# Gated convolution block on eight cores: w_o scaled by VectorE in eight parts, four Silu result buffers, gate biases loaded later

### Which function is being tuned?

```
shift1, scale1, gate1, shift2, scale2, gate2 = split(silu(c) @ w_ada + b_ada)
h  = layernorm(x) * (1 + scale1) + shift1
a_val, a_gate, b_gb, b_gc, b_x, g_a, g_b = split(h @ w_in + b_in)
u  = causal_depthwise_conv31(a_val * sigmoid(a_gate)) + conv_a_b
u  = silu(layernorm(u, ln_a_g, ln_a_b));        y_a = u @ w_a_out + b_a_out
v  = b_gb * causal_depthwise_conv3(b_gc * b_x); y_b = v @ w_b_out
merged = sigmoid(g_a) * y_a + sigmoid(g_b) * y_b
x  = layernorm(alpha * x + (1 + gate1) * (merged @ w_o + b_o), ln1_g, ln1_b)
h  = layernorm(x) * (1 + scale2) + shift2
x  = layernorm(alpha * x + (1 + gate2) * (relu(h @ w_up + b_up)**2 @ w_down + b_down), ln2_g, ln2_b)
```

### What was edited?

VectorE multiplies w_o by g1b in eight parts of 128x1024, one after each of the last eight units of `gbs` of block 1; GpSimd no longer does. The Silu pieces have four result buffers: two lie where `cbf`, `csq` were, two where `wt` was. The wait for the copies moves from ScalarE to the merge on VectorE, whose `tb` now shares memory with the first two. In block 1, Silu pieces 12 to 15 go one to a unit over units 0 to 3 of `gbs` (before: two and two over units 0 and 1). The two gate biases, 512 KB each, are loaded by SyncE after the relayout copies of the first half of `glu` of block 0. Three waits of SyncE name other events to suit.

```diff
-           {**{("x", 10 + i): [2 * i, 2 * i + 1] for i in range(6)}, ("g", 0): [12, 13], ("g", 1): [14, 15]}]
+           {**{("x", 10 + i): [2 * i, 2 * i + 1] for i in range(6)}, **{("g", i): [12 + i] for i in range(4)}}]
...
-    nb = [sb(OFF_WT + i * 4096, [128, 2 * R, NPH], BF16, "nb") for i in range(2)]
+    nb = [sb(o_, [128, 2 * R, NPH], BF16, "nb") for o_ in [OFF_TMP + 6144, OFF_TMP + 10240, OFF_WT, OFF_WT + 4096]]
...
-                P.wait_ge(*g_wo.at(h))
+                P.wait_ge(*v_wo.at((h, 3)))
...
-            if jb >= 2:
-                A.wait_ge(*d_u2[jb - 2].at(b))
...
-                i = act.activation(nb[jb % 2][:, s_, :], cbuf[b][:, jb, s_, :], AF.Silu,
+                i = act.activation(nb[jb][:, s_, :], cbuf[b][:, jb, s_, :], AF.Silu,
...
+                    if b == 1 and n >= 8:
+                        scale_wo((n - 8) // 4, n % 4)
+
+        def scale_wo(h, k):
+
+            V.wait_ge(*d_wo[h].at(0))
+            part = wo[h][:, 2 * k:2 * k + 2, :]
+            dve.tensor_tensor(part, part, g1b[:, h * 512:(h + 1) * 512].unsqueeze(1).broadcast_to([128, 2, 512]), ALU.mult).then_inc(*v_wo.step((h, k)))
...
+                    V.wait_ge(*d_u2[0].at(b))
+                    V.wait_ge(*d_u2[1].at(b))
...
-        for h in range(2):
-            G.wait_ge(*d_wo[h].at(0))
-            pool.tensor_tensor(wo[h], wo[h], g1b[:, h * 512:(h + 1) * 512].unsqueeze(1).broadcast_to([128, 8, 512]), ALU.mult).then_inc(*g_wo.step(h))
...
-                i = sp.dma_start(out=u2[b][:, 2 * jb:2 * jb + 2, q * NPH:(q + 1) * NPH], in_=nb[jb % 2][q:128:R])
+                i = sp.dma_start(out=u2[b][:, 2 * jb:2 * jb + 2, q * NPH:(q + 1) * NPH], in_=nb[jb][q:128:R])
...
-                S.wait_ge(*d_u2[2 + t % 2].at(1)) if t < 2 else S.wait_ge(*v_nm.at((1, 7, 1)))
+                S.wait_ge(*d_u2[(2, 3, 1, 1)[t]].at(1))
+                if t == 3:
+                    S.wait_ge(*p_cv.at((1, 15)))
...
-        for i, gb_ in enumerate((g1b, g2b)):
-            sp.dma_start(out=gb_, in_=bg_d[:, i * D:(i + 1) * D]).then_inc(*d_bg[i].step(0, 16))
...
+                if b == 0 and g == 0:
+                    for i, gb_ in enumerate((g1b, g2b)):
+                        sp.dma_start(out=gb_, in_=bg_d[:, i * D:(i + 1) * D]).then_inc(*d_bg[i].step(0, 16))
...
-                S.wait_ge(*v_nm.at((0, 7, 1)))
+                S.wait_ge(*d_u2[1].at(0))
```

### What did one profiled run look like?

How to read it: one execution, slowest core, us unless ns; L and a number is a source line. 1 busy time by engine, 2 the same in 40 slices (tenths; PEclk the granted TensorE clock), 3 DMA queues, 4 the chain that set the end, 5 groups by cost and what they waited for, 6 DMA issues and landing times.

```text
span 1205.7 us, 17872 instructions; the slowest of 8 cores (1193.8 to 1205.7 us)
## 1 busy us (share of the span) xinstructions
PE 1107.5 (92%) x6256; PEld 553.5 (46%) x6256; DVE 656.4 (54%) x1093; ACT 410.2 (34%) x743; POOL 177.7 (15%) x143
## 2 busy tenths in 40 slices
PE   1299999899999999966999999999999999999995
PEld 1256766344444465422444444444444434444442
DVE  6233867635552276755588767786025842220557
ACT  3132446524441244831355544545100033330000
POOL 4001011121100000125122112120060000002400
PEclk9999999999999999988999999999999999999998
DMA  9999949996545752595447575555865299555512
GB/s 210 168 166 169 133 54 139 171 234 105 71 71 88 113 82 37 83 183 100 68 107 140 106 165 112 127 105 125 188 97 85 94 205 176 81 77 90 79 53 87
DMA packets 152199, 142.98 MB, mean 119 GB/s; under 512 B 37904, under 2 KB 140688, under 8 KB 151856
## 3 DMA queue, kind: packets, MB, share of 16 engines
q0 software_dynamic: 104144, 86.65, 51.1%
q1 hardware_dynamic: 47968, 55.20, 16.7%
HBM read 203.16 MB, written 16.78 MB: 182 GB/s over the span
## 4 chain that ended last, share of the span: by engine, by line
PE 76%; DMA 9%; DVE 6%; ACT 4%; issue 2%; SPq 1%; another core or an unknown queue 1%; POOL 0%; DVEq 0%; ACTq 0%; POOLq 0%
PE bank L317 46%; PE bank L538 15%; PE bank L431 9%; DMA wb<-w_up 4%; DMA wada<-w_ada 4%; PE bank L389 3%; ACT nb L705 2%; DMA u<-nb 2%; DVE dg L962 2%; PE bank L411 1%; SPq L1341 1%; PE bank L312 1%; DVE x1r L1073 1%; DVE cbuf L958 1%
## 5 line engine op out<-in xcount | busy, mean ns | idle before, releaser
L317 PE MATMUL bank<-hT,wb 128*128 128x512 bf16 (+2 forms) x2048 | 416.1, 357 | 18.2 <-ACT sg L673 13.4
L317 PEld LDWEIGHTS bank<-hT,wb 128*128 128x128 bf16 x2048 | 197.9, 98 | 207.2 <-issue 30.4
L317 PE MATMUL bank<-h2T,wb 128*128 128x512 bf16 x1024 | 226.1, 381 | 5.1 <-DMA wb<-w_up 5.1
L538 PE MATMUL bank<-wb,fT 128*128 128x512 bf16 x1024 | 221.3, 379 | 1.2 <-ACT rr L793 1.2
L673 ACT ACTIVATE sg<-bank,pvec 128x512 f32<-128x512 f32 (+2 forms) x170 | 109.3, 645 | 235.4 <-PE bank L317 223.6
L317 PEld LDWEIGHTS bank<-h2T,wb 128*128 128x128 bf16 x1024 | 100.1, 98 | 126.0 <-issue 8.7
L538 PEld LDWEIGHTS bank<-wb,fT 128*128 128x128 bf16 x1024 | 100.2, 98 | 122.2 <-issue 1.7
L793 ACT ACTIVATE rr<-bank,pvec 128x512 bf16<-128x512 f32 x128 | 86.1, 688 | 117.5 <-PE bank L317 115.6
L1104 DVE TENSOR_TENSOR fT<-rr 128x512 bf16<-128x512 bf16 x128 | 63.5, 509 | 113.3 <-ACT rr L793 113.1
L633 ACT ACTIVATE slot<-slot,eps 128x1 f32<-128x1 f32 (+1 forms) x65 | 18.1, 296 | 260.7 <-DVE slot L1124 233.5
L1116 DVE TENSOR_TENSOR gt<-bank,g2b 128x512 f32<-128x512 f32 x32 | 21.8, 680 | 108.1 <-PE bank L538 108.1
(11 more groups left out here) (103 smaller groups left out, 1040.7 us busy)
## 6 DMA issues: line engine op xcount, KB each, us to landing
wb<-w_in POOLq DMA_DIRECT2D x18, 1024.0 KB, 16.4
wb<-w_up POOLq DMA_DIRECT2D x16, 1024.0 KB, 10.8
wb<-w_down POOLq DMA_DIRECT2D x16, 1024.0 KB, 8.6
wada<-w_ada POOLq DMA_DIRECT2D x12, 1024.0 KB, 22.8
wb<-w_in POOLq DMA_DIRECT2D x20, 512.0 KB, 8.8
xt<-xs SPq DMA_DIRECT2D x16, 512.0 KB, 10.8
x<-xs SPq DMA_DIRECT2D x16, 512.0 KB, 5.8
x1d<-x SPq DMA_DIRECT2D x16, 512.0 KB, 3.2
```

What stands on the lines that cost most here:

```text
L317: i = pe.matmul(out, lhs(kc), rhs(kc), start=(kc == 0), stop=(kc == KC - 1))
L538: i = pe.matmul(bank[t], fT[:, fc, t * 128:(t + 1) * 128], wb[w % NWB][:, kc, :], start=(fc == 0), stop=(fc == FC - 1))
```

### What were the times without the change?

| what | value |
|---|---|
| median of 3 runs | 1205.59 us |
| profiled execution: its time / its span on the slowest core | 1206.69 / 1205.7 us |
| spans of the eight cores | 1193.8 to 1205.7 us |
| TensorE / VectorE / ScalarE / GpSimd busy | 92% / 54% / 34% / 15% |
| granted TensorE clock, 480 to 560 us | 0.87 |
| TensorE busy, 480 to 560 us | 58.19 of 80 us |
| one VectorE tensor_tensor of 128x1024 on cbuf, with mean or rstd (L958) | 1.22 to 1.23 us |
| first 60 us: queue q1 (SyncE's loads), 5.77 MB | 34.9% of 16 engines |
| first 60 us: queue q0 (GpSimd's loads), 5.57 MB | 70.7% of 16 engines |
| g1b, g2b: issued at / issue to landing | 9.5 and 10.1 / 26.2 and 27.7 us |
| VectorE's first operation on g1b (L891) | at 111.1 us |
| ur<-u copies, 66 KB each: median issue to landing | 9.4 us |

### What happened to the run time?

The kernel now needs 3.0% less time.

The kernel after takes 1170.56 us (median of 4 runs, 1169.64 to 1171.57) against 1205.71 us in the same session: ratio 0.9703, 95% interval 0.9685 to 0.972, or 35.1 us less. In a third session it measured 1175.37 against 1209.51 us, ratio 0.9709 (0.9679 to 0.974).

What follows compares the result with a forecast made beforehand. TensorE, 92% busy, was taken to bound the kernel. Gains of 11.7, about 12, about 5 and 3 us gave 32 us gross; less 3 us for late loads, 29 us, so 1176.5 us, range 1169 to 1186 us.

Steps and rivals of the forecast that it cites:

- TensorE's waits as the place of the gain: TensorE bounds the kernel; the change aims at three of its waits, the largest two in gbs of block 1.
- the wait on the 3-tap matrices: In gbs of block 1, TensorE stood 11.7 us for VectorE's late dg3 build; all 11.7 us counted as gain.
- the wait on ScalarE: Silu pieces waiting for a buffer copy held TensorE 8.9 of 13.4 us, largest in gbs of block 1; about 12 counted.
- matmuls at half clock after each halt: After each halt eight matmuls took 3.57 us where 1.73 is usual; three such restarts return about 5 us.
- The 11.7 us of the scaling of w_o: In gbs of block 1, GpSimd's two 8.0 us multiplications of w_o fill VectorE's 16.96 us dg3 build; 11.7 us gained.
- Late loads, minus 3 us: VectorE may wait 1 to 5 us for w_o near unit 8, mostly hidden; biases are close too; 3 us off.
- The start, 3 us: At the start, 15.9 us are waits for w_ada; moving 1.05 MB of gate biases is worth 3.8 us, 3 counted.
- The strongest way to the other side: Late biases hold TensorE about 10 us, w_o holds VectorE 10 us twice, clock drops: near 1209 us; slower 0.02.

### Why the prediction came close, and what it had wrong

The forecast was 1176.5 us, 29 us gained; measured were 1170.56 us and 35.1 us, inside the range of 1169 to 1186 us.

**The main cause of the gain is that ScalarE no longer waits for a Silu result buffer.** With the four buffers alone put into the kernel before, the time fell by the ratio 0.9763, 28.6 us of 1205.7; the whole change is at 0.9703. Put back to two buffers, the kernel after rose to 0.9851, and TensorE waited 13.6 us for ScalarE's gate value where it had waited 1.1 us. These waits came from ScalarE's fixed order: a Silu piece stood for the copy out of its buffer (6.6 us on the profiled core of that run), and the gate value that TensorE's next bank needed stood behind it. Part of what the buffers bring is a second stall that went with the first, as told below.

**TensorE's waits as the place of the gain: right.** The forecast counted 11.7 us for the wait on the 3-tap matrices, about 12 us for the wait on ScalarE and about 5 us for matmuls at half clock after each halt. On the mean core the part from the last layer-norm sums of block 1 to the MLP down, in which the 3-tap stage of block 1 lies, shrank by 23.6 us and block 0 by 4.4 us: 28.0 against the 28.7 us of these three terms. Each of the three is of the forecast size for the whole change. The waits on ScalarE fell by 11.2 us on the mean core, those on the matrices by 11.6 us, and 5.2 us are time in which TensorE was at work and now works faster: 4.0 us in block 1, 1.2 us in block 0. On the profiled core before, the granted clock was 0.50 from 519.3 to 529.5 us and from 546.6 to 556.8 us, and 1.00 in the rest of that part; it fell each time while TensorE stood, in the waits of 8.9 and 11.7 us that ended at 525.9 and 553.2 us. In the kernel after it was 1.00 throughout. Before, eight matmuls of 512 columns took 3.57 us just after the first of these halts and 1.73 us later, a ratio of about two; by the Trainium skill, page "TensorE: Matmul & The Clock Gate", section "What's actually happening", the clock has just the levels 1.2 and 2.4 GHz, which the trace agrees with.

**The 11.7 us of the scaling of w_o: right for the change as a whole, but not a gain that the move to VectorE brings by itself.** The reading was right that GpSimd's two 8.0 us multiplications held VectorE's build of one matrix for 17 us. The Trainium skill says, page "SBUF — State Buffer", section "Who interferes with whom", that a VectorE instruction with two SBUF inputs contends with a GpSimd instruction that reads SBUF, and one with at most one SBUF input, outside the two-port performance modes, does not. The runs agree: beside GpSimd's multiplications of 8.0 us builds of 0.55 us took 5.1 to 8.0 us, or 17 us where they came ahead of both, while VectorE's multiplication of a PSUM bank kept its 0.69 us. But what this cost TensorE depended on when the two met. TensorE was ready for the matrix 5.5 us after its build began, with and without the new buffers. Before, ScalarE's halt put the stage so late that the first half of w_o had landed (at 532.3 us) when TensorE's eighth unit let GpSimd go at 534.9 us. GpSimd issued two loads and multiplied at once; the build came 0.7 us ahead of the first multiplication, during the second issue, and was held for both of them, 17.04 us: a wait of 11.7 us. With four buffers the stage runs ahead of w_o, GpSimd stands 7.0 to 8.4 us for it on the profiled cores, and the build comes after the first multiplication has begun. It is then held to the end of that one alone: with the four buffers alone put into the kernel before, the build took 7.99 us and TensorE's wait on the matrices was 2.6 us on the profiled core, the most of all eight, and 1.5 us on the mean core. In block 1 the buffers alone bring 22.0 us, VectorE's scaling alone 13.4 us, both 23.6 us: on top of the buffers the move to VectorE is worth 1.6 us. In whole times that step is hardly told apart: with GpSimd put back into the kernel after, the ratio was 0.9716 (0.9681 to 0.9751) against 0.9703.

**Late loads, minus 3 us: over-counted.** VectorE waited 5.76 us for w_o, at the upper end of what was feared and a little beyond it, and 1.8 us for the first bias, but TensorE lost 0.4 us on the profiled core. In another session VectorE waited 6.8 and 3.3 us, and TensorE lost at most 1.5 us on any core to the first and 0.2 us to the second: it had banks and a matrix in hand. A wait of VectorE that is shorter than what TensorE has in hand costs almost nothing.

**The start, 3 us: right in size, though the first measurement shows more.** The term took the 1.05 MB of gate biases by their packets' own time, 3.8 us, and rounded down. Up to the first matmul with a gate's weights the mean core gained 5.9 us in the profiled executions of the two kernels. Of this 3.3 us are less waiting for w_ada; 2.5 us are less waiting for the first weights of w_in, which no other pair of runs repeats. In two other sessions kernels with the biases late reached that point 3.0 to 3.4 and 3.2 to 3.6 us sooner than kernels with them early. At the 197 GB/s that the DMA engines moved in the first 52 us the biases would be 5.3 us, which is too much. With only the biases put back to the start the kernel took 1177.60 us, ratio 0.9737 against 0.9703 and 0.9709, which points the same way, but the 95% intervals overlap.

**The rest is the spread of the cores, which no term held.** The metric is the slowest core. The mean core gained 32.7 us in the profiled executions, which is the 28.0 and 5.9 us above less 1.1 us lost in the MLP down (0.7 us of it waiting for w_up). The slowest core gained more because the spread of the cores shrank, from 11.9 to 6.3 us; in another session, over several executions of each kernel, from 16.6 to 11.2 us. That is 2.4 us of the 35.1 (in the other session 3.4 us of 34.8). It came in both sessions, but why the cores draw together was not looked into. So the forecast fell 6 us short mostly by three terms: 3 us taken off for late loads that cost next to nothing, this spread, and the 2.5 us of w_in.

**The strongest way to the other side** was both late loads biting, with the builds of the 3-tap matrices delayed and the clock down again. The waits did appear on VectorE, 5.76 and 1.8 us, but the one for w_o once and not twice, and the clock stayed at 1.00.

What stays open: why a build that comes while GpSimd issues its last load ahead of a row of operations is kept out between them, when one that comes inside an operation gets in at its end. No run put anything between GpSimd's load and its multiplications in the kernel before, so whether that alone would have removed most of the 11.7 us is not shown. The schedule of the last four Silu pieces was never run apart from the buffers.

### What carries over to other kernels?

Waits that share a stage are not a list of separate prizes: undo each part from the finished kernel and add each alone to the old one, since the first fix here moved the stage against a load and took most of another stall of 11.7 us with it. Before a slow helper operation is moved to another engine, look at what decides when it starts and whom it then meets. A wait of an engine off the critical path is priced by what the critical engine has in hand (here 5.76 us of VectorE's waiting cost it 0.4 us), and a load taken out of a saturated start was worth about its packets' own time (3.0 to 3.6 us within a session, against 3.8 us by that reckoning and 5.3 us by the rate of the stretch). Before a gain is put down to a change, see whether a second pair of runs repeats it.

### What did the runs show of the hardware that was not expected?

A VectorE operation with two SBUF inputs that came while GpSimd issued a DMA right ahead of a row of its own operations waited for the whole row, however it was cut: 17.04 us over two of 8.0 us (16.96 us on the chain), 17.87 us over eight of 2.1 us. The same operation arriving inside one got in at that one's end: 6.66 and 7.99 us over the first of two, 0.72 us over the first of eight. The kernel with two Silu buffers shows the first case again, on another pair of operations:

```profile
553.08 0.89 POOL L1204 DMA_DIRECT2D wb<-w_a_out  x1
553.97 4.23 POOL L1220 TENSOR_TENSOR x<-x,bob 128x1024 f32<-128x1024 f32 x2
...
553.29 6.00 DVE L1048 TENSOR_TENSOR wo<-wo,g1b 128x1024 bf16<-128x1024 bf16 x1
```

A part of 1.22 us took 6.00 us, to 1.1 us past the end of both additions. In all three cases GpSimd was issuing a DMA when the VectorE operation came, 0.7 us ahead of the recorded start of the row. Over all cores of the ten traces, 359 VectorE operations with two SBUF inputs began during a DMA issue with a row of GpSimd tensor_tensor directly behind it: 352 were held, each of them to the end of the row, and 7 were not. Where GpSimd had stood idle just before its row instead, all 26 VectorE operations that were under way when the row began kept their time. Issuing a DMA alone does not hold VectorE: in the kernel after the part at 533.11 us kept its 1.22 us while GpSimd issued from 532.91 us on. So it is the issue with the row right behind it that goes with the long wait; no experiment took the two apart.
